# Residual x of a chunk loaded in one piece to where WO's result lies, in a hybrid encoder block on eight cores

## The edit

The x of a WO result is no longer taken from an `xr` tile. A new step **XW** (one for each chunk) loads all 1024 features of the chunk, 2.1 MB, in one transfer from `xT` to `x1(j)` itself, and VectorE's addition (line 1128 before) reads and writes that place. XW stands behind the first GA group of its chunk; it waits until the last down group of the chunk before has read `big`. The last chunk's stands inside its attention, behind the parts of the first two heads, whose keys it overwrites. The `xr` tiles now serve the down groups alone: three are loaded behind WO's last group, and each later refill stands 20 steps (`XLAT`) behind its group and no longer four; in the last two chunks it is four as before. At the start, POOL's casts wait for `xs1`, the landing of x tile 1, and ScalarE executes one Square of a single column (`warm`) before anything else.

```diff
+XLAT = 20
...
-        if e[0] == "GA" and e[1] == 0 and e[2] == 0:
-            place += [("XL", n, 0) for n in range(NXR)]
+        if e[0] == "GA" and e[1] < NST - 1 and e[2] == 0 or e[0] == "P" and e[1] == NST - 1 and e[2] == v0 - 6 * NST:
+            place.append(("XW", e[1], 0))
+        if e[0] == "WO" and e[1] < NST - 1 and e[2] == 7:
+            place += [("XL", 8 * e[1] + n, 0) for n in range(NXR)]
         if e[0] == "WO":
-            late += [(1, ("SP", e[1], e[2])), (1, ("XL", uses + NXR, 0))]
-            uses += 1
+            late += [(1, ("SP", e[1], e[2]))]
         if e[0] == "D2":
-            late += [(1, ("OUT", e[1], e[2])), (4, ("XL", uses + NXR, 0))]
+            late += [(1, ("OUT", e[1], e[2])), (XLAT if e[1] < NST - 2 else 4, ("XL", uses + NXR, 0))][:1 + (uses % 8 < 8 - NXR or e[1] == NST - 2)]
             uses += 1
...
                 elif kind == "XL":
...
-                    k, cj, dc = tb.xkey[n]
-                    if k == "W":
-                        src = xT_d[dc * 128:(dc + 1) * 128, cj * T:(cj + 1) * T]
+                    slot = j % NXR
+                    if j >= NXR:
+                        sp.wait_ge("xo%d" % slot, 16 * (j // NXR))
+                    k, cj, dc = tb.xkey[j]
+                    sp.wait_ge("xd%d" % dc, 16 * (cj + 1))
+                    nc.sync.dma_start(out=xr[:, slot, :], in_=x1_d[cj % 2, dc * 128:(dc + 1) * 128, :]).then_inc(sm["xr%d" % slot], 16)
+                elif kind == "XW":
+                    if j == 0:
+                        sp.wait_ge("cs", 16)
+                        sp.wait_ge("tb", 16)
+                        sp.wait_ge("xn", 8)
+                    elif j < NST - 1:
+                        sp.wait_ge("pe_d", G["D2", j - 1, 7] + 1)
                     else:
-                        sp.wait_ge("xd%d" % dc, 16 * (cj + 1))
-                        src = x1_d[cj % 2, dc * 128:(dc + 1) * 128, :]
-                    nc.sync.dma_start(out=xr[:, slot, :], in_=src).then_inc(sm["xr%d" % slot], 16)
+                        sp.wait_ge("pe_p", tb.first_part[j] + 8 * NST)
+                    nc.sync.dma_start(out=x1(j), in_=xT_d[:, j * T:(j + 1) * T].rearrange("(a p) t -> p a t", p=128)).then_inc(sm["xw"], 16)
...
+            po.wait_ge("xs1", 16)
             for hf in MAIN:
...
+            ac.wait_ge("sg", 3)
+            nc.scalar.activation(out=small[:, SM_E + 4:SM_E + 5], in_=ones_f[:, 0:1], func=AF.Square).then_inc(sm["warm"], 1)
...
                 elif kind == "WO":
-                    n = tb.xuse["W", j, i]
                     ve.wait_ge("pe_d", done)
-                    ve.wait_ge("xr%d" % (n % NXR), 16 * (n // NXR + 1))
...
-                    nc.vector.scalar_tensor_tensor(out=x1(j)[:, i, :], in0=bank(*key)[:], scalar=0.5, in1=xr[:, n % NXR, :],
+                    ve.wait_ge("xw", 16 * (j + 1))
+                    nc.vector.scalar_tensor_tensor(out=x1(j)[:, i, :], in0=bank(*key)[:], scalar=0.5, in1=x1(j)[:, i, :],
                                                    op0=ALU.mult, op1=ALU.add).then_inc(sm["x1"], 1)
```

More of the change, by code:

```diff
@@ L367, in __init__ @@
                 g += 1
-            if kind in ("WO", "D2"):
-                self.xuse[kind[0], j, i] = nx
+            if kind == "D2":
+                self.xuse["D", j, i] = nx
                 nx += 1
@@ L432, in wait_ge @@
             self.passed[name] = value
-SEMS = ("cst", "su", "sg", "pi", "cs", "csj", "pe_d", "pe_s", "pe_p",
+SEMS = ("warm", "cst", "su", "sg", "pi", "cs", "csj", "pe_d", "pe_s", "pe_p",
         "ms", "sqx", "xn", "zs", "z", "kt", "v", "cu", "tg", "ta", "xsq", "rb", "tf", "ex", "mk", "oe", "osq", "sin", "lam",
-        "rx", "h1", "rq", "rk", "y", "tb", "cv", "mx", "ao", "am", "x1", "xa", "xq", "h2", "gs", "bg", "out", "oc", "on", "on1",
+        "rx", "xw", "h1", "rq", "rk", "y", "tb", "cv", "mx", "ao", "am", "x1", "xa", "xq", "h2", "gs", "bg", "out", "oc", "on", "on1",
         "ro") + tuple("w%d" % i for i in range(NW)) + tuple("c%d" % i for i in range(NW)) + tuple("s%d" % i for i in range(NW)) + tuple(
@@ L610, in sync_program @@
                 elif kind == "XL":
[L611 to L619, removed]
-                    k, cj, dc = tb.xkey[n]
-                    if k == "W":
-                        src = xT_d[dc * 128:(dc + 1) * 128, cj * T:(cj + 1) * T]
-                    else:
-                        sp.wait_ge("xd%d" % dc, 16 * (cj + 1))
-                        src = x1_d[cj % 2, dc * 128:(dc + 1) * 128, :]
-                    nc.sync.dma_start(out=xr[:, slot, :], in_=src).then_inc(sm["xr%d" % slot], 16)
+                    slot = j % NXR
[11 more added lines that the diff above has]
+                        sp.wait_ge("pe_d", G["D2", j - 1, 7] + 1)
+                    else:
+                        sp.wait_ge("pe_p", tb.first_part[j] + 8 * NST)
+                    nc.sync.dma_start(out=x1(j), in_=xT_d[:, j * T:(j + 1) * T].rearrange("(a p) t -> p a t", p=128)).then_inc(sm["xw"], 16)
                 elif kind == "SP":
@@ L1022, in dve_program @@
                     if j == 0:
+                        ve.wait_ge("warm", 1)
                         ve.wait_ge("lam", 1)
@@ L1121, in dve_program @@
                 elif kind == "WO":
-                    n = tb.xuse["W", j, i]
                     ve.wait_ge("pe_d", done)
-                    ve.wait_ge("xr%d" % (n % NXR), 16 * (n // NXR + 1))
-                    if j == 0 and i == 0:
-                        ve.wait_ge("cs", 16)
-                        ve.wait_ge("xn", 8)
-                    nc.vector.scalar_tensor_tensor(out=x1(j)[:, i, :], in0=bank(*key)[:], scalar=0.5, in1=xr[:, n % NXR, :],
+                    ve.wait_ge("xw", 16 * (j + 1))
+                    nc.vector.scalar_tensor_tensor(out=x1(j)[:, i, :], in0=bank(*key)[:], scalar=0.5, in1=x1(j)[:, i, :],
                                                    op0=ALU.mult, op1=ALU.add).then_inc(sm["x1"], 1)
```

## What the kernel has to compute

```python
h = _rmsnorm(x, g_mix[l])
z = jnp.einsum('bsd,dc->bsc', h, w_in[l])       # single combined input projection
bc, cc, vc, q, k, va, gc_pre, ga_pre = jnp.split(z, SPLIT_IDX, axis=-1)
y_c = _short_conv_mixer(bc, cc, vc, conv_w[l]) @ w_conv_out[l]
y_a = _diff_attention(q, k, va, ...) @ w_attn_out[l]
x = x + (g_c * y_c + g_a * y_a) @ w_o[l]
h2 = _rmsnorm(x, g_ffn[l])
gt, up = jnp.split(h2 @ w_gate_up[l], 2, axis=-1)
x = x + (jax.nn.silu(gt) * up) @ w_down[l]
```

## Where the time went without the edit

| | |
|---|---|
| median of 3 runs | 2311.08 us (2309.65 to 2671.97) |
| profiled execution | 2312.49 us, span 2311.4 (core 6) |
| the other cores | 2301.3 to 2307.0 us |
| first cast issued by POOL | 2.04 us after the start |
| PE busy | 94% of the span |
| transfers | 371 MB, 161 GB/s on average |

### One profiled run, no edit

The page is one execution under the profiler, slowest core; times in us unless marked ns, Lnnn a source line. Parts: engine busy times, 40 slices in busy tenths (PEclk is TensorE's granted clock), DMA queues, the critical chain, the costliest instruction groups (busy, mean ns, idle before and its releaser), DMA issues.

```text
span 2311.4 us, 47568 instructions; the slowest of 8 cores (2301.3 to 2311.4 us)
## 1 busy us (share of the span) xinstructions
PE 2181.1 (94%) x16719; PEld 1153.8 (50%) x17024; DVE 1071.7 (46%) x2453; ACT 1044.2 (45%) x1761; POOL 113.1 (5%) x140
## 2 busy tenths in 40 slices
PE   5878899899999999999999999999999999999899
PEld 2434445455454555555554555555555545555344
DVE  6775545544455544535446344453444353222332
ACT  3543443145433554355543555535565446664110
POOL 1001110010001000010000100001000001000100
PEclk9989999999999999999999999999999999999899
DMA  9764998778576534564345543445333454224644
GB/s 188 162 208 115 226 206 188 215 204 196 168 219 206 171 128 130 192 192 140 118 142 171 183 137 111 137 158 183 120 119 107 138 171 136 83 89 148 208 159 151
DMA packets 120840, 371.15 MB, mean 161 GB/s; under 512 B 13344, under 2 KB 14240, under 8 KB 120480
## 3 DMA queue, kind: packets, MB, share of 16 engines
q1 hardware_dynamic: 109264, 327.70, 43.6%
q0 software_dynamic: 11344, 40.38, 11.1%
HBM read 341.81 MB, written 66.58 MB: 177 GB/s over the span
## 4 chain that ended last, share of the span: by engine, by line
PE 78%; DVE 6%; DMA 6%; issue 5%; ACT 4%; SPq 1%; DVEq 0%; ACTq 0%; POOL 0%; POOLq 0%
PE bank L746 22%; PE bank L713 15%; PE bank L753 11%; PE ob L781 10%; PE sc L764 6%; PE bank L699 6%; PE bank L730 3%; PE bank L718 2%; PE bank L724 2%; DMA out<-xr 2%; DMA wsc<-wS 1%; ACT Pb L890 1%; DMA xr<-xT 1%; ACT oS L902 1%; DMA big<-x 1%
## 5 line engine op out<-in xcount | busy, mean ns | idle before, releaser
L746 PE MATMUL bank<-h,wS 128*128 128x512 bf16 x2696 | 633.7, 381 | 18.1 <-DVE big L1149 5.7
L890 ACT ACTIVATE Pb<-sc 128x768 bf16<-128x768 f32 (+3 forms) x576 | 519.5, 950 | 193.0 <-PE sc L764 191.9
L746 PEld LDWEIGHTS bank<-h,wS 128*128 128x128 bf16 x2816 | 266.3, 98 | 293.1 <-issue 19.7
L713 PE MATMUL bank<-h,wS 128*128 128x512 bf16 x1551 | 371.7, 384 | 10.5 <-DMA wS<-wsc 5.3
L781 PE MATMUL ob<-Vs,Pb 128*128 128x129 bf16 x4224 | 333.6, 221 | 8.4 <-ACT oS L898 8.1
L753 PE MATMUL bank<-big,wS 128*128 128x512 bf16 x1350 | 319.0, 381 | 4.3 <-ACT scrU L849 0.8
L781 PEld LDWEIGHTS ob<-Vs,Pb 128*128 128x128 bf16 x4224 | 261.3, 98 | 103.7 <-issue 17.6
L1141 DVE SCALAR_TENSOR_TENSOR scrM<-scrM,bank 128x512 f32<-128x512 f32 x176 | 120.9, 687 | 305.1 <-ACT scrM L883 304.8
L713 PEld LDWEIGHTS bank<-h,wS 128*128 128x128 bf16 x1600 | 152.7, 99 | 188.3 <-issue 24.5
L883 ACT ACTIVATE scrM<-bank 128x512 f32<-128x512 f32 x176 | 104.8, 595 | 268.0 <-PE bank L746 267.0
L753 PEld LDWEIGHTS bank<-big,wS 128*128 128x128 bf16 x1408 | 133.8, 98 | 144.4 <-issue 6.7
(11 more groups left out here) (135 smaller groups left out, 1728.9 us busy)
## 6 DMA issues: line engine op xcount, KB each, us to landing
wS<-wsc SPq DMA_DIRECT2D x400, 512.0 KB, 3.9
wS<-wblk POOLq DMA_DIRECT2D x65, 512.0 KB, 8.8
wsc<-wS SPq DMA_DIRECT2D x49, 512.0 KB, 9.3
xr<-xT SPq DMA_DIRECT2D x64, 256.0 KB, 4.7
xr<-x1s SPq DMA_DIRECT2D x64, 256.0 KB, 3.9
out<-xr SPq DMA_DIRECT2D x64, 256.0 KB, 3.7
x1s<-big SPq DMA_DIRECT2D x56, 256.0 KB, 5.2
xs<-x SPq DMA_DIRECT2D x26, 512.0 KB, 5.0
```

The costliest lines, as they stand in the source:

```text
L713: ins = nc.tensor.matmul(bank(*key)[:], lhsT=w_(hf, j, o + k), rhs=h1[:, j % 2, k, :], start=(k == 0), stop=(k == 7))
L746: ins = nc.tensor.matmul(bank(*key)[:], lhsT=w_(H_GU + i, j, o + k), rhs=h2[:, k, :], start=(k == 0), stop=(k == 7))
L890: nc.scalar.activation(out=Pb[:, k % 4, :, 0:w], in_=sc[k % 2][:, :, 0:w], func=AF.Exp, scale=0.125).then_inc(sm["ex"], 1)
```

## Measured

The kernel now needs 0.56% less time.

The median is 2298.4 us against 2311.5 us of the kernel before, timed beside it: a ratio of 0.9944, 95% interval 0.9926 to 0.9961. That is 12.9 us, between 9 and 17, where 24.6 were forecast for core 6. Both medians leave out the executions in which the cores of one die showed a lower granted clock (three of the changed kernel, 2345.75 to 2662.27 us, and two of the kernel before, beside four of each that count). The profiled execution took 2298.48 us.

The account below looks back on a forecast made before the run. PE, busy 94% of the span, was taken as the bound, so only its waits and slow-clock time could come back. 2.3 + 6.2 + 7.0 - 1 + 10.1 = 24.6 us gave 2287 us, range 2270 to 2306.

Parts of the forecast that it names:

- My likeliest case, 2287: Whole kernel: all terms come as summed, 24.6 us gained, ending at 2287 us; chance 52%.
- The rival that gave half of the waits another name: WO and 429: ScalarE, POOL or VectorE holds PE for half of what transfers did; 2299 us, chance 16%.
- the signs that the prediction itself set for being wrong: VectorE waits for `xr` at down groups, PE for `wS` behind the large load, or slow stretches follow other waits.
- Start, 2.3: Start: held casts and early table load bring the transpose with the third tile to about 22.0, 2.3 us earlier.
- WO of chunk 0, 6.2: WO of chunk 0: additions no longer wait for a transfer; PE's waits and slow matmuls go, 6.2 us gained.
- Down groups of chunk 0, 7.0: Down groups of chunk 0: PE's 5.29 us wait for a late weight half and slow matmuls go, 7.0 us.
- Refills, -1: Down groups of chunk 0: five later `xr` refills are mostly in time, costing 1 us; ends 0 and 11.5.
- Last chunk, 10.1: Last chunk: WO additions run at PE's pace, waits of 7.4 us and 2.7 of slow matmuls go; 10.1 us.
- WO of chunks 1 to 6, 0: WO of chunks 1 to 6: PE hardly waited, and load plus weight half, 14.1 us, fit in 19.5; 0 gained.
- the 13.9 from which I had the rival decide: Chunks 1 to 6: the large load delays weights once it takes over 13.9 us; 2319 us, chance 7%.

Follow-up runs that it names:

- pool_adds: The changed kernel, but in WO of chunk 0 POOL makes no weight cast until it has added up all eight groups' squares; ratio 0.9913 to the kernel before.
- xlat4: The changed kernel, but `xr` refills stand 4 steps behind their down group in every chunk, not 20; ratio 0.9932 to the kernel before.
- xlat14: The changed kernel, but `xr` refills stand 14 steps behind their down group, not 20; ratio 0.9899 to the kernel before.
- xw_late: The changed kernel, but in chunks 1 to 6 the one-piece load of x is issued behind the last AO group; 2320.0 us in one run.

## Review

### Why the prediction was right and where it was wrong

The direction and the range were right: 2298.4 lies within 2270 to 2306. My likeliest case, 2287, was not what happened; 12.9 us are half of the 24.6 that I had added up. The rival that gave half of the waits another name had 2299, and that it came so near is in part luck: it is right about POOL's adds at WO, but at 429 PE waited for nothing any more, and the other half of the loss came from the refills, which it does not name. By the signs that the prediction itself set for being wrong, two came: VectorE waits for `xr` at the down groups, and slow stretches follow other waits at WO and at the down groups.

- *Start, 2.3.* 3.0 in the mean. Two of its premises missed: tile 0 did not land at 5.5 (its Square ran at 7.15 on core 2 and 6.18 on core 6; the first root came at 7.6 to 8.7, near the forecast 8.0), and the first K group did not stay at 18.9 but lay between 17.5 and 22.8. The step that paid was tile 3's Square, 19.62 before, 16.45 now.
- *WO of chunk 0, 6.2.* **This step failed.** The waits it counts did go, and up to the last WO addition the gain was 8.4 us. What I left out is what is late next: POOL's additions behind a cast that waits for a store. I had it as an end ("0, if POOL or ScalarE keeps PE there") and took the other one. 1.0 us was left; pool_adds shows the cause by bringing 7.5 us more at the first gate-up result, though only 3.4 to 4.8 of them reach the end. POOL's timeline of before has it: its cast at 238.35 had waited 1.11 us for such a store, with two additions behind.
- *Down groups of chunk 0, 7.0.* The wait for the weight half and the slow matmuls went as said; xlat4 brings both back.
- *Refills, -1.* **Mis-sized.** I took the lead from the second refill (6.9 us) and the landings of before (2.8/5.2/9.2), where, as I read xlat4, SP's own waits for out tiles kept the traffic down; the change takes these waits away. The first refill decided: issued behind a weight load, it took 12.1 us on core 6 (10.3 to 14.5 over the cores, 3.7 to 6.5 in xlat4, which has the waits), and cost 4.7 us of PE's waiting and 1.7 of slow matmuls, 6.4 in all, within my end of 11.5. xlat14 shows that the number of steps decides whether PE waits for it.
- *Last chunk, 10.1.* 11.7 on core 6, 7.3 in the mean. I summed core 6's wins and wrote that all cores come together; the others had less to win, and core 2 became the slowest.
- *WO of chunks 1 to 6, 0.* The 0 came, by a sum in which two sizes were off and made up for each other. On core 6 the load landed in 9.6 to 13.6 us in these chunks, not in 8.5 (8.6 and 16.5 are the last chunk's and chunk 0's); on core 7 it took up to 15.1, over the 13.9 from which I had the rival decide, and still nothing waited. In chunk 1 the load issued at 440.50 took 13.4 us, the weight half issued behind it at 441.76 took 14.0, where 7.1 was the most before, and PE did not wait for it. From the load's issue to the half's landing these are 15.2 us where the sum had 8.5 + 5.6 = 14.1: the load took longer, and the half landed 1.9 us behind it, not 5.6. So 13.9 us for the load alone was no limit. VectorE's waits for x there (20.4 us a core before) are gone, and PE gained 0.2.

By the Trainium skill (DMA: Bandwidth & Descriptors, Queues, rings and completion order) each DMA engine takes one queue's descriptors in ring order; the trace agrees: the load landed at 453.9 and the half behind it, a quarter of its size, at 455.7, not ahead of it. The same section of the Trainium skill says that a later descriptor may finish its write before an earlier one; that a half can't pass the load was my own step, and it held here.

### What to carry to other kernels

When a wait is removed, walk every engine that feeds the next join and look for what stands in its queue ahead of the work that join needs; here a 0.6 us cast waiting for a store gave back 7 us of 8, of which half or so would have lasted to the end. A refill needs a place between two failures: too early and the queue waits for the slot, too late and the data is late; and a landing measured while the queue's own waits hold the traffic down (5.2 us here) is not the landing once they are gone (12.1). And with eight cores, sum the terms for each core, since the slowest one changes.

### What the runs showed of the hardware

- A cast-heavy stretch fills the DMA engines. In the changed kernel the share is 1.01 from 240 to 260 and 1.02 to 1.03 from 366 to 399, two thirds of it or more the casts' queue, and 256 KB issued there as the first refill took 10.3 to 14.5 us over the cores, against 3.0 for the quickest refill.
- Behind PE's pauses of 3.7 to 7.5 us shown above stand matmuls at the lower of its two clock levels, 1.2 against 2.4 GHz (3.57 to 3.62 us for 8 instead of 1.89; granted clock 0.73 in the window 399 to 410): such a pause costs some 1.7 us or more beyond itself. Behind the 3.19 us of xw_late there is no such stretch (15 matmuls in 3.40 us).
- 2.1 MB in one transfer and in eight took the same time from the first issue to the last landing in chunk 1 (13.4 and 13.0 us).

The windows of the changed kernel, core 6, behind the first two points (stretch, length, busy us by engine, PEclk, DMA share, GB/s):

```profile
386.00:399.00 13.00, 9.19 (x53) 4.50 (x51) 0.80 (x3) 2.88 (x7) 1.06 (x2) 0.97 1.03 220
399.00:410.00 11.00, 10.20 (x58) 4.94 (x59) 4.40 (x8) 2.23 (x3) 0.53 (x1) 0.73 0.65 161
```
